# A ring of six gather slots and five weight buffers, where there were seven and three

## The chip, the core and the metric

The kernel runs on one core of a Trainium2 chip. The core has a matrix engine (PE, with its weight loads shown as PEld), a vector engine (DVE), a scalar engine (ACT), a general engine (POOL), which here issues the gathers, and a sequencer (SP), which issues most other transfers; sixteen DMA engines serve the transfers of all of them. The engines run their own instruction lists in order and wait for each other on semaphores. The metric is the time of one execution on the device, in microseconds (us); lower is better.

## The reference

One inference step of a two-layer decoder trunk over a prompt of 512 rows and 8 sample rows of width 1024, all in float32. Layer 0 mixes with a gated short convolution and a dilated attention (with cached keys and values for the sample rows), layer 1 with a causal pooling. Behind each mixer stands the same expert step, and this is where most of the time goes:

```python
def retrieve(hb):
    q = (hb @ wq).astype(jnp.float32).reshape(chunk, PEER_HEADS, 2, PEER_HALF)
    s = jnp.einsum('nhcd,hckd->nhck', q, sk)
    sv, si = lax.top_k(s, PEER_TOPK)
    cand = (sv[:, :, 0, :, None] + sv[:, :, 1, None, :]).reshape(chunk, PEER_HEADS, PEER_TOPK * PEER_TOPK)
    cs, ci = lax.top_k(cand, PEER_TOPK)
    ...
    expert = i1 * N_KEYS + i2
    g = jax.nn.softmax(cs, axis=-1)
    act = jax.nn.gelu(jnp.einsum('nd,nhkd->nhk', hb, u_tab[expert]).astype(jnp.float32), approximate=False)
    return jnp.einsum('nhk,nhkd->nd', (g * act).astype(hb.dtype), v_tab[expert])
```

Each row picks 16 of 16384 experts for each of 8 heads and needs the expert's row of `u_tab` (a dot product) and of `v_tab` (a weighted sum).

## The kernel before

The two tables lie side by side as `peer_uv`, so that one expert is one row of 2048 numbers, 8 KB. One *gather* (line 747) fetches one expert row for each of the 128 rows of a tile: 128 rows of 8 KB, 1 MB. A *task* is one head of one tile, 16 gathers; a layer has 4 tiles of 8 heads and one task for the 8 sample rows with 8 gathers, so 520 gathers a layer and 1040 in all.

The gathers go round a ring of `SLOTS` slots, the tensor `RING`. Gather number `use` lies in slot `use % SLOTS`. Its life has five steps, each on another engine, each in order: POOL waits until the accumulation of gather `use - SLOTS` has freed the slot (`v_freed`) and issues it; the transfer lands (`landed`, one semaphore for each slot); DVE multiplies the first half with the tile's row and sums (`product`, line 1587); ACT makes gelu, gate and a diagonal matrix of the gates (`diagonal`, lines 1198 to 1202; four such matrices, `DIAGS`); PE multiplies the diagonal with the slot's second half into an accumulator (`accumulate`, line 1041, four matmuls), which frees the slot.

Everything else is woven into this loop: the mixers of the second prompt half and of layer 1, the queries (`q`) and scores (`sc`) of the next tiles, the searches for the top 16. `agenda()` gives every such *piece* a place, counted in gathers, by spreading the pieces evenly between given points; PE, ACT and DVE run the pieces of a place right behind the gather of that place. Before the first gather all engines run an *opening* of the pieces needed by then; there, the ring's memory holds the cached keys and values, the subkeys and other things of the first mixer. In the agenda, the dense part is the first: projections, attention and output projection of the second half, then its queries.

The projections (`w_in_ab`, `w_out_ab`, `peer_wq`) come in *chunks* of 128 columns, 512 KB, 4 KB for each partition, into the tensor `WCH` of `NW` buffers. `chunk_list()` numbers them in the order of the pieces. SP loads the first `NW` of them at its start; later, at the place of piece n, it waits until PE has finished that piece (`wait_full`) and loads chunk n + `NW` into the buffer that this frees (line 562). PE waits in `across` (line 796) and `along` (line 807) for the chunk's semaphore. SP's list holds in the same order the norm weights (line 569), the cached keys and values (lines 585 to 587, 573) and the stores, and SP waits in order.

```python
            def gather(tau, k):

                use = first(tau) + k
                if use >= SLOTS:
                    pool.wait_ge(v_freed, use - SLOTS + 1)
```

Of the kernel before, what the change touches and what calls it, by code (L numbers as in the profile page):

```python
# [52 lines left out]
GW = D // NG  # L53
PS = max(POOL_W) - 1
WC = P
NW = 3
BT = T // 2
BN = BT * P
HT_N = BN + B
NB = 5  # L60
ACC_BANKS = (6, 4)
SLOTS = 7
ROW = 2 * D
DVE_LAG = 3
ADD_AT = 3
# [184 lines left out]
def is_sample(tau):  # L250
    return tau % TASKS == T * PH
# [7 lines left out]
def first(tau):  # L259

    return tau * TOP - tau // TASKS * (TOP - PAIRS)
# [57 lines left out]
def build(nc, x_prompt, x_sample, state_conv, state_win_k, state_win_v, state_pool, norm_mix, w_in_ab,  # L319
# [5 lines left out]
    with ctx:  # L325
        def sb(name, shape, dt=f32):
            return ctx.enter_context(nc.sbuf_tensor(name, shape, dt))

        def sem(name):
            return ctx.enter_context(nc.semaphore(name))  # L330
# [5 lines left out]
        SC = sb("SC", [P, T * HC * NK + 2 * NK])  # L336
        RING = sb("RING", [P, SLOTS * ROW])
        WCH = sb("WCH", [P, NW, KD, WC])
        KT = sb("KT", [P, CA, SEQ])
# [121 lines left out]
        sk_loaded = sem("sk_loaded")  # L461
        w_loaded = [sem(f"w_loaded{n}") for n in range(NW)]
        kv_loaded = [sem(f"kv_loaded{n}") for n in range(2)]
# [27 lines left out]
        sexp_ready = sem("sexp_ready")  # L491
        landed = [sem(f"landed{s}") for s in range(SLOTS)]
        ring_cleared = sem("ring_cleared")
# [15 lines left out]
        def wait_full(eng, name):  # L509
            b, use = JOBS[name]  # L510
            eng.wait_ge(bank_full[b], use + 1)
# [26 lines left out]
        def wait_chunk(eng, piece):  # L538
            n = CHUNKS.index(piece)
            eng.wait_ge(w_loaded[n % NW], 16 * (n // NW + 1))  # L540
            return WCH[:, n % NW, :, :]

# [3 lines left out]
        def _(sp):  # L546
# [5 lines left out]
            def load_chunk(n):  # L552
# [7 lines left out]
                else:  # L560
                    src = peer_wq[piece[1], piece[3]]
                sp.dma_start(WCH[:, n % NW, :, :], src).then_inc(w_loaded[n % NW], 16)

# [27 lines left out]
            def front(piece):  # L591
                kind = piece[0]
                if piece in CHUNKS and CHUNKS.index(piece) + NW < len(CHUNKS):
                    wait_full(sp, piece)
# [98 lines left out]
        def _(pool):  # L693
# [47 lines left out]
# [5 lines that stand above are left out]
                at = pidx[:, k:k + 1] if is_sample(tau) else idx[:, tau % SETS, k:k + 1]  # L746
                pool.indirect_dma_start(  # L747
                    rows[:, use % SLOTS, :], None, peer_uv.rearrange("l e n -> (l e) n"),
                    bass.IndirectOffsetOnAxis(ap=at, axis=0),
                ).then_inc(landed[use % SLOTS], 16)  # L750

# [974 lines left out]
```

## Time and profile before

| | |
|---|---|
| median of 3 runs | 3117.82 us (3115.86 to 3122.54) |
| the profiled execution | 3122.88 us, of which the profile's span is 3121.1 us |
| busy in the span | PE 85%, DVE 67%, ACT 41%, POOL 38% |
| the gathers' DMA queue | 87.8% of sixteen DMA engines' span |
| the chain that ended last | 41% in gathers, 32% PE, 8% ACT, 7% DVE |
| first gather issued | 299.6 us after the start |

The profile is one execution. Its busy times are those of each engine; a share of DMA is the mean over the sixteen DMA engines. A group's row gives the source line, the engine, the operation, what it writes and reads, the count, the busy time, the mean of one, and then the engine's idle time just before these instructions with the one that ended it.

### The profile page before, as it was taken

What the parts mean: (1) busy time and instruction counts of PE and PEld (TensorE: products, weight loads), DVE (VectorE), ACT (ScalarE), POOL (GpSimd) and SP (SyncE); (2) the same over time, 40 slices, a digit from 0 to 9 for tenths busy, and PEclk for the clock granted to TensorE, in tenths of its full rate; (3) what the DMA queues carried; (4) which work ended last, traced back from release to release, by engine and by line L of the source; (5) the groups of instructions that cost most, each with busy time, mean ns of one, the idle gap of its engine ahead of it and who ended that gap; (6) DMA issues with size and microseconds to landing.
All of it is one profiled execution on the core that took longest, in us unless ns stands there. A gap on an engine that the chain in (4) does not pass through costs nothing.

```text
span 3121.1 us, 28094 instructions
## 1 busy us (share of the span) xinstructions
PE 2647.9 (85%) x7627; PEld 1310.5 (42%) x7627; DVE 2101.5 (67%) x5113; ACT 1275.5 (41%) x3700; POOL 1172.5 (38%) x1088
## 2 busy tenths in 40 slices
PE   6688989999988887888798978887898977777777
PEld 5456546555544443333344434332344432222222
DVE  3444675678676766687766777777666766677666
ACT  1112343555444343444433344444444444444444
POOL 2000343333443333444343344444344444444442
PEclk9889999999999999999999999998999999999999
DMA  8845999999999999999999999999999999999998
GB/s 304 295 171 207 419 395 398 410 394 396 409 408 420 420 420 387 419 421 421 390 406 411 402 376 414 422 421 385 421 419 420 409 403 416 418 417 410 421 412 344
DMA packets 181215, 1221.28 MB, mean 391 GB/s; under 512 B 21340, under 2 KB 21608, under 8 KB 47033
## 3 DMA queue, kind: packets, MB, share of 16 engines
q0 software_dynamic: 150528, 1124.11, 87.8%
q1 hardware_dynamic: 30529, 95.38, 8.4%
q8 instruction: 61, 1.00, 0.1%
q14 instruction: 97, 0.79, 0.1%
HBM read 1213.68 MB, written 38.37 MB: 401 GB/s over the span
## 4 chain that ended last, share of the span: by engine, by line
DMA 41%; PE 32%; ACT 8%; DVE 7%; issue 3%; POOL 1%; DVEq 0%; ACTq 0%; POOLq 0%
DMA RING<-in_peer_uv,idx 41%; PE PSUM L1041 24%; PE PSUM L796 6%; DVE RING L1587 4%; ACT diag L1202 2%; ACT L1198 2%; ACT gate L1199 1%; ACT L1178 1%; ACT act_h L1198 1%; DVE H L1244 1%; POOL RING L747 1%; PE PSUM L1032 1%; PE PSUM L778 0%; PE PSUM L807 0%; DVE H L1257 0%
## 5 line engine op out<-in xcount | busy, mean ns | idle before, releaser
L1041 PE MATMUL PSUM<-RING,diag 128*128 128x512 f32 (+1 forms) x4160 | 1995.4, 620 | 400.3 <-ACT diag L1202 395.1
L1587 DVE CUSTOM_DVE_ANT_0 RING<-RING,H 128x1024 f32<-128x1024 f32 x1032 | 1264.1, 1225 | 777.1 <-DMA RING<-in_peer_uv,idx 770.5
L747 POOL DMA_INDIRECT RING<-in_peer_uv,idx x1024 | 1130.5, 1104 | 1672.2 <-PE PSUM L1041 1565.8
L1041 PEld LDWEIGHTS PSUM<-RING,diag 128*128 128x128 f32 (+1 forms) x4160 | 754.7, 192 | 1523.0 <-ACT diag L1202 843.7
L1198 ACT ACTIVATE act_h<-dots 128x1 f32<-128x1 f32 x1040 | 207.5, 199 | 1053.6 <-DVE dots L1587 1051.4
L1202 ACT ACTIVATE diag<-ident,gate 128x128 f32<-128x128 f32 x1024 | 411.1, 402 | 34.7 <-PE PSUM L1041 1.2
L796 PE MATMUL PSUM<-HT,WCH 128*128 128x264 f32 (+1 forms) x1664 | 390.6, 389 | 6.5 <-DMA WCH<-in_w_in_ab 5.0
L796 PEld LDWEIGHTS PSUM<-HT,WCH 128*128 128x128 f32 x1664 | 317.3, 193 | 80.4 <-issue 29.7
L1199 ACT ACTIVATE gate<-act_h,ex 128x1 f32<-128x1 f32 x1024 | 301.5, 294 | 33.3
L1086 ACT ACTIVATE YT<-PSUM 128x264 f32<-128x264 f32 (+2 forms) x68 | 27.1, 399 | 245.5 <-PE PSUM L796 234.2
L1198 ACT ACT_TABLE_LOAD x91 | 116.8, 1283 | 4.4 <-DVE dots L1587 2.8
L1587 DVE DVE_READ_ACCUMULATOR2_ANT dots<- 128x1 f32 x1040 | 85.2, 82 | 0.0
L1178 ACT ACT_TABLE_LOAD x66 | 84.7, 1283 | 1.1
L1108 ACT ACTIVATE H<-H,negm 128x128 f32<-128x128 f32 (+3 forms) x32 | 18.0, 561 | 146.5 <-DVE negm L1372 146.5
L778 PE MATMUL PSUM<-ident,H 128*128 128x128 f32 (+1 forms) x200 | 35.6, 304 | 30.9 <-DVE H L1257 23.2
L1086 ACT ACTIVATE HT<-PSUM 128x512 f32<-128x512 f32 (+3 forms) x43 | 21.1, 492 | 98.1 <-PE PSUM L796 73.3
L736 POOL DMA_DIRECT2D out_win_v_sample<-in_state_win_v x8 | 3.9, 492 | 151.4 <-PE PSUM L796 145.8
L796 PE MATMUL PSUM<-YT,WCH 128*128 128x264 f32 (+1 forms) x256 | 59.3, 391 | 0.6 <-DVE YT L1443 0.6
L1032 PEld LDWEIGHTS PSUM<-SKT,YT 128*128 128x128 f32 (+1 forms) x320 | 41.8, 172 | 33.4 <-issue 29.2
L796 PEld LDWEIGHTS PSUM<-YT,WCH 128*128 128x128 f32 x256 | 49.6, 194 | 12.1 <-issue 4.5
L1368 DVE TENSOR_TENSOR H<-PSUM,MASKED 128x128 f32<-128x128 f32 (+3 forms) x32 | 15.6, 488 | 56.6 <-PE PSUM L816 56.2
L1032 PE MATMUL PSUM<-SKT,YT 128*128 128x128 f32 (+1 forms) x320 | 49.6, 278 | 0.0
(189 smaller groups left out, 1439.8 us busy)
## 6 DMA issues: line engine op xcount, KB each, us to landing
WCH<-in_peer_wq SPq DMA_DIRECT2D x64, 512.0 KB, 7.9
WCH<-in_w_in_ab SPq DMA_DIRECT2D x48, 512.0 KB, 7.7
RING<-in_peer_uv,idx POOLq DMA_INDIRECT x1024, 12.5
out_win_k_sample<-in_state_win_k POOLq DMA_DIRECT2D x8, 2046.0 KB, 10.4
out_win_v_sample<-in_state_win_v POOLq DMA_DIRECT2D x8, 2046.0 KB, 9.6
WCH<-in_w_out_ab SPq DMA_DIRECT2D x16, 512.0 KB, 6.9
RING<-in_state_win_k SPq DMA_DIRECT2D x16, 256.0 KB, 8.8
RING<-in_state_win_v SPq DMA_DIRECT2D x16, 256.0 KB, 4.2
```

The costliest lines, as they stand in the source:

```text
L747: pool.indirect_dma_start(rows[:, use % SLOTS, :], None, peer_uv.rearrange("l e n -> (l e) n"), bass.IndirectOffsetOnAxis(ap=at, axis=0),) ...
L778: last = nc.tensor.transpose(out[0:cols, n * width:n * width + rows], src, ident[0:rows, 0:rows])
L796: last = nc.tensor.matmul(out[:, 0:width], w[:, k, :], rows[:, k, 0:width], start=(k == 0), stop=(k == KD - 1))
L1032: last = nc.tensor.matmul(out[0:m, j * P:(j + 1) * P], qp[:, hc % 2, j * P:j * P + m], SKT[:, hc, :], start=True, stop=True)
L1041: last = nc.tensor.matmul(PSUM[0:out_n, accumulator(n) + half, :], diag[:, use % DIAGS, 0:out_n], rows[:, use % SLOTS, D + half * 512:D + ...
L1086: emptied(nc.scalar.activation(out, src, ACT.Copy, scale=scale), name)
L1178: nc.scalar.activation(ex[:, par, :], cs[:, par, :], ACT.Exp, bias=ncs[:, par:par + 1], accum_out=exsum[:, par:par + 1]).then_inc(gates_ex ...
L1198: chain(nc.scalar.activation(act_h[:, st, column], dots[:, st, column], ACT.Gelu))
L1199: chain(nc.scalar.activation(gate[:, st, column], act_h[:, st, column], ACT.Copy, scale=weight))
L1202: nc.scalar.activation(diag[:, use % DIAGS, 0:n], selector, ACT.Copy, scale=gate[:, st, column]).then_inc(diag_ready, 1)
L1244: V.tensor_tensor_reduce(out=Hv[0:n, s, :], in0=X[0:n, s, :], in1=X[0:n, s, :], scale=1.0, scalar=0.0, op0=ALU.mult, op1=ALU.add, accum_ou ...
L1587: V.tensor_tensor_reduce(out=u, in0=u, in1=row, scale=1.0, scalar=0.0, op0=ALU.mult, op1=ALU.add, accum_out=dots[:, tau % SETS, k:k + 1]). ...
```

## The change

```diff
-NW = 3
+NW = 5
 ...
-SLOTS = 7
+SLOTS = 6
```

One slot of `RING` has 2048 numbers for each partition, 8 KB; two chunk buffers of 4 KB take its place, so the memory in use stays the same. `NW` is read by the tensor's shape, by the chunks' semaphores (five instead of three), by `load_chunk`, by the number of chunks loaded at SP's start and by the distance n + `NW`. `SLOTS` is read by the tensor's shape, by the semaphores `landed` (six instead of seven), by `product` and `accumulate` for the place of a gather, and by `gather` for its wait. The uses of the ring's memory in the opening fit into six slots.

The order of the instructions on PE, DVE, ACT and POOL is the same before and after; the numbers of the semaphores and slots alone differ. On SP the chunk loads stand two places earlier among the other transfers. At SP's start (names are written tensor <- read tensor, each row a transfer, x the number in a row):

```order
 L662 DMA X<-in_x_sample 8x1024
 L569 DMA G<-in_norm_mix 128x1024
-L562 DMA WCH<-in_w_in_ab 128x1024 x3
+L562 DMA WCH<-in_w_in_ab 128x1024 x5
 L666 DMA RING<-in_conv_w 12x128
 L667 DMA RING<-in_state_conv 16x512
```

Two more chunks are loaded ahead of the convolution's weights and, behind these, the subkeys and the first cached keys. Later on SP, where the first half's output projection ends and the queries of layer 0 begin, around the load of the norm weights `G`:

```order
 L587 DMA RING<-in_state_win_v 64x512
 L573 DMA RING<-RING 1x16x32
-L562 DMA WCH<-in_w_out_ab 128x1024 x5
-L562 DMA WCH<-in_peer_wq 128x1024 x3
+L562 DMA WCH<-in_w_out_ab 128x1024 x3
+L562 DMA WCH<-in_peer_wq 128x1024 x5
 L569 DMA G<-in_norm_mix 128x1024
 L562 DMA WCH<-in_peer_wq 128x1024 x3
```

Five of the query chunks, not three, are loaded before the norm's weights.

## Rows read from the trace of the kernel before

**Rows 1.** The page: DMA busy share in 40 slices (tenths), and GB/s

```profile
DMA  8845999999999999999999999999999999999998
GB/s 304 295 171 207 419 395 398 410 394 396 409 408 420 420 420 387 419 421 421 390 406 411 402 376 414 422 421 385 421 419 420 409 403 416 418 417 410 421 412 344
```

**Rows 2.** Stretches: length; PE, PEld, DVE, ACT, POOL busy; clock; DMA share; GB/s

```profile
425.00:890.00 465.00, 436.21 (x1458) 247.63 (x1457) 333.24 (x820) 235.29 (x615) 181.55 (x159) 0.97 0.99 400
...
1250.00:1450.00 200.00, 169.19 (x403) 71.67 (x402) 148.81 (x354) 88.57 (x263) 90.38 (x81) 0.96 1.01 421
```

**Rows 3.** The page's groups: product on DVE, gather on POOL

```profile
L1587 DVE CUSTOM_DVE_ANT_0 RING<-RING,H 128x1024 f32<-128x1024 f32 x1032 | 1264.1, 1225 | 777.1 <-DMA RING<-in_peer_uv,idx 770.5
L747 POOL DMA_INDIRECT RING<-in_peer_uv,idx x1024 | 1130.5, 1104 | 1672.2 <-PE PSUM L1041 1565.8
```

**Rows 4.** Timeline, a quiet step: start, us, engine, line, operation, [idle before <-releaser]

```profile
2717.67 1.98 PE L1041 MATMUL PSUM<-RING,diag 128*128 128x512 f32 x4 [0.50 <-ACT diag L1202]
...
2717.86 1.23 DVE L1587 CUSTOM_DVE_ANT_0 RING<-RING,H 128x1024 f32<-128x1024 f32 x1 [0.64 <-DMA RING<-in_peer_uv,idx]
...
2719.69 0.40 ACT L1202 ACTIVATE diag<-ident,gate 128x128 f32<-128x128 f32 x1
2719.93 0.94 POOL L747 DMA_INDIRECT RING<-in_peer_uv,idx  x1 [1.26 <-PE PSUM L1041]
...
2720.15 1.99 PE L1041 MATMUL PSUM<-RING,diag 128*128 128x512 f32 x4 [0.49 <-ACT diag L1202]
2720.35 1.23 DVE L1587 CUSTOM_DVE_ANT_0 RING<-RING,H 128x1024 f32<-128x1024 f32 x1 [0.65 <-DMA RING<-in_peer_uv,idx]
```

**Rows 5.** Line 747, issue to landing, by stretch: 425:890 (two rows), 1250:1450, 2170:2520

```profile
L747 POOL DMA_INDIRECT RING<-in_peer_uv,idx x159: 932/938/1928, 423.8 to 883.3; - x159
...
DMA to landing us min/median/max: 5.4/9.4/13.1
...
DMA to landing us min/median/max: 9.5/12.5/14.2
...
DMA to landing us min/median/max: 8.0/12.5/15.4
```

**Rows 6.** Timeline, a long wait of POOL near 2140 us, and DVE's products

```profile
2131.80 0.94 POOL L747 DMA_INDIRECT RING<-in_peer_uv,idx  x1 [1.55 <-PE PSUM L1041]
2144.27 1.08 POOL L747 DMA_INDIRECT RING<-in_peer_uv,idx  x1 [11.54 <-PE PSUM L1041]
2145.99 1.44 POOL L747 DMA_INDIRECT RING<-in_peer_uv,idx  x1 [0.64 <-PE PSUM L1041]
...
2149.94 1.23 DVE L1587 CUSTOM_DVE_ANT_0 RING<-RING,H 128x1024 f32<-128x1024 f32 x1 [3.23 <-DMA RING<-in_peer_uv,idx]
```

**Rows 7.** Timeline, two more long waits of POOL

```profile
439.49 1.79 POOL L747 DMA_INDIRECT RING<-in_peer_uv,idx  x1 [10.29 <-PE PSUM L1041]
...
1935.66 1.64 POOL L747 DMA_INDIRECT RING<-in_peer_uv,idx  x1 [7.36 <-PE PSUM L1041]
```

**Rows 8.** Timeline, POOL in the dense stretch

```profile
691.38 0.94 POOL L747 DMA_INDIRECT RING<-in_peer_uv,idx  x1 [5.63 <-PE PSUM L1041]
697.63 0.94 POOL L747 DMA_INDIRECT RING<-in_peer_uv,idx  x1 [5.32 <-PE PSUM L1041]
```

**Rows 9.** The chunks' tile after 350 us: engine's idle time before it (us, times); landing

```profile
  issue: 30.9, 126
...
DMA to landing us min/median/max: 3.4/7.9/13.2
```

**Rows 10.** Waits in the opening (us in total, times, longest), and its first stretch

```profile
DVE RING L1404 <- DMA RING<-RING: 32.0, 3, 20.5
...
PE PSUM L796 <- DMA WCH<-in_w_in_ab: 5.0, 2, 3.2
...
PE PSUM L807 <- DMA WCH<-in_w_in_ab: 0.8, 1, 0.8
...
0.00:100.00 100.00, 73.19 (x423) 60.18 (x424) 37.66 (x88) 15.45 (x45) 21.38 (x40) 0.98 0.85 308
```

## The prediction

> **What bounds the kernel now.** I read the page's 40 slices first, then the stretches, then one step of the loop, then the waits. The DMA digits say where the time lies: from the fifth slice to the last but one DMA stands at 9, at 387 to 422 GB/s in most slices [rows 1]. The stretches say it more sharply: cut into eight, 300 us to 3100 us has a DMA share of 0.99 to 1.01, at 400 GB/s (425:890) to 421 GB/s (1250:1450), and POOL, which issues the gathers, is busy under half the time [rows 2]. So the ring of gathers, 1 MB each, is paced by the transfers. The groups say the same from the other side: DVE's product waits 770.5 us for gathers, and POOL waits 1565.8 us for PE to free a slot, that is, it has always a gather ready to go [rows 3].
>
> One quiet step shows the price of a gather: two products start at 2717.86 and 2720.35 us, each after a wait for the transfer: **2.49 us a step**. The same rows give a slot's lap: product start to the end of diag 2.23 us (2717.86 to 2720.09), 0.06 us more to PE's first matmul, PE 1.99 us, and from PE's end (2719.65) to POOL's issue (2719.93) 0.28 us [rows 4]. Issue to landing has a median of 12.5 us in the quiet stretch 1250:1450, but its least value anywhere is 5.4 us [rows 5]; the difference is time spent behind earlier gathers. The shortest lap is therefore 0.28 + 5.4 + 2.23 + 0.06 + 1.99 = 10.0 us. Seven slots give 7 x 2.49 = 17.4 us, so the DMA queue holds 7.4 us of work in reserve; six give 14.9 us and 4.9 us in reserve. Six suffice for an undisturbed ring. The question is what the reserve is used for.
>
> **The change, part by part.** (a) *The slot.* POOL waits for the gather six before, not seven before; no instruction is added or moved on PE, DVE, ACT or POOL. Whenever PE frees no slot for a while, the DMA queue runs dry one gather sooner, so a disturbance costs between nothing (shorter than the reserve of 4.9 us) and 2.49 us (it empties the queue of seven already). What lies behind POOL's wait is only the next gather, in order; behind the late landing stand DVE's product, ACT's gate and PE's accumulation, which have nothing else to hurry.
>
> Long waits first. At 2131.80 POOL issues, then waits 11.54 us for PE, and the next product but one waits 3.23 us for its transfer, at 2149.94: the queue did run dry with seven [rows 6]. There are six such waits over 9 us, the first at 439.49 (10.29 us), the last this one [rows 6, 7]. With one gather less queued, each dry time begins a full step earlier: 6 x 2.49 = **14.9 us**. One wait lies between the two reserves, 7.36 us at 1935.66 [rows 7]; its excess over 4.9 is 2.46, but the queue is not always full, nor always empty at the end: I give this and some smaller ones together **2 us** (0 to 12: in the stretch 2170:2520 landing never falls under 8.0 us, 2.6 us above the least, about the step that is taken away [rows 5], so shorter waits should be covered there).
>
> Then the dense stretch, 425 to 890 us, where PE also computes projections and attention: 159 gathers in 465 us, 2.92 us a step, and a median of only 9.4 us from issue to landing [rows 5]. The reserve there is 9.4 - 5.4 = 4.0 us in the middle; one step taken away leaves 1.1 us. POOL's waits of 5.63 and 5.32 us, one right after the other, show how unevenly PE frees slots here [rows 8]. A lap of six is one shortfall at most: 159 / 6 = 26.5 laps. If half of them fall short, by half a step of 2.49 us, that is 13 x 1.24 = 16 us; the one long wait of this stretch is in the term above, so **15 us**. Ends: nothing, where PE, busy 436.2 of 465 us [rows 2], has enough queued that a late gather finds it still at work; and 26.5 x 2.49 = 66 us, where every lap falls short by a step. PE's backlog and the median speak for a value in the lower part; hence a quarter of the way up.
>
> The Trainium skill (DMA: Bandwidth & Descriptors, Bandwidth) puts a 1 MB transfer issued from GpSimd at 6.15 us of DMA time, to which the issue would come; by it the dense reserve would be some 2.3 us, an estimate from that page, less than a step, so that nearly all 26.5 laps would fall short and the dense term be about 33 us rather than 16. The least landing here, 5.4 us with the issue in it, speaks against it [rows 5]. The same section holds a core's HBM share to about 358 GB/s; by that a dry step would be 2.93 us and the six waits 17.6 us. The trace moves 421 GB/s in the quiet stretch [rows 2], so the row decides.
>
> (b) *The chunks.* The five buffers let SP load five chunks ahead. What they can save is PE's wait for a chunk. After 350 us there is none: PE's idle time before these matmuls is its own issue, and chunks land in 7.9 us in the middle [rows 9]. In the opening there are three, two of 5.0 us together on the projections and one of 0.8 us, 5.8 us in all [rows 10]. PE is the busy engine there, and the chunk that comes late was asked for only when the third before it was done; five ahead should remove all three. Not all of it reaches the end: behind them DVE waits 32.0 us, once 20.5, for rows of the cached keys [rows 10], and those transfers are asked for by SP in the order of the pieces, so they move along only where the queue lets them. I take **-4 us** (-5.8 to +3.4, where the 1 MB more that is loaded at the start, at the 308 GB/s of the first 100 us, delays the keys or the first rows instead [rows 10]). Later the same bytes move, two chunks earlier: nothing on a queue that is full either way.
>
> Sum: 14.9 + 2 + 15 - 4 = 27.9, about **+28 us** on the profiled execution of 3122.9 us (span 3121.1), so 3151. The median of the runs is 3117.8, 5 us below the profiled one; the terms are stretches of the ring, which do not depend on that, so I add them to the median: **3146 us**, 0.9% slower.
>
> **Rivals.** *The reserve was never needed (not slower).* Mechanism: the ring's lateness stays under PE's backlog in the dense stretch, and after each long wait the freed slots come faster than DMA takes them (POOL's issues at 2144.27 and 2145.99 are 1.72 us apart, under 2.49 [rows 6]), so that what is lost at its start is refilled. Then only the opening's 4 to 5.8 us count: 3112 to 3118 us. It decides if the waits of DVE for gathers do not grow. Against it: refilling a queue does not give back time in which DMA stood still, and DMA has a share of 1.00 over such stretches [rows 2]. I give it 0.13, most of it inside the bound of no change.
>
> *The dense stretch becomes the ring's own bound (much slower).* A lap there holds PE's other work too: if laps exceed six steps regularly, nearly every one falls short, and the later stretches in which PE has other work join. Price: the upper end 66, 14.9 for the long waits, up to 12 for the others, less 4 for the opening: +77 to +89, 3195 to 3207 us, and more if the later stretches lose more than 12. It decides where the median of issue to landing, 9.4 us, falls to 6 us or under. For it: the reserve's middle would be 1.1 us. Against it: the busy PE absorbs. I give it 0.15.
>
> *The opening turns worse.* The 16 copies of the cache and the chunks share DMA, and the wait of 20.5 us for keys [rows 10] could grow by several us. It would add 5 to 10 us to the forecast; it is inside its range.
>
> **How the numbers follow.** Forecast 0.72 (3122 to 3190), not slower 0.13, much slower 0.15. A measurement of this kernel tells 0.2%, 6 us, from no change. Of the 0.13 I put 0.04 on faster (under 3112) and 0.09 on same; the forecast's lower edge adds 0.03 to same: faster 0.04, same 0.12, slower 0.84. The range runs from 3118 (long waits at half price, nothing in the dense stretch and the opening's gain in full make 3119.5) to 3200 (into the third case): outside are a tenth below and a tenth above.
>
> **What would show it.** DVE's wait for gathers grows by about 25 us and the issue-to-landing medians fall by about a step everywhere (12.5 to 10, 9.4 to under 7); the six long waits stay as long or are longer, and the dry time behind each is 2.5 us longer. The stretch 425:890 grows by 10 to 20 us, the last one from 2520 to 3100 by almost nothing. In the opening the three waits for chunks are gone, and the first gather is issued some 4 us earlier than before. Wrong would be: a quiet step over 2.49 us, since then six slots do not cover the lap; or the late stretches growing as much as the dense one, since then the reserve does something that I have not seen, such as evening out the sixteen engines.

## The result

| | before | after |
|---|---|---|
| median | 3118.02 us (3115.86 to 3122.54, 4 runs) | 3163.24 us (3159.25 to 3169.61, 4 runs) |
| span of the profiled execution | 3121.1 us | 3162.3 us |
| first gather issued | 299.6 us | 292.1 us |

The kernel became slower: the ratio is 1.0137, with a 95% interval of 1.0117 to 1.0158. The predicted 3146 us was 17 us too low; the range of 3118 to 3200 us holds the time.

The page of after, DMA share in 40 slices and GB/s (it answers to [rows 1]):

```profile
DMA  8956999989999999999999999999999999999998
GB/s 320 312 181 224 405 379 405 390 350 372 375 396 419 420 420 383 416 421 420 375 405 397 403 365 402 421 416 372 413 416 412 400 394 414 421 414 415 414 422 353
```

Look at the eighth to the twelfth slice, the dense stretch. Before, they stood at 394 to 410 GB/s; now they read 390, 350, 372, 375 and 396, and the ninth DMA digit is an 8. The last third hardly differs.

Stretches of after, with the columns of [rows 2]: length; PE, PEld, DVE, ACT, POOL busy; granted clock; DMA share; GB/s.

```profile
425.00:890.00 465.00, 426.89 (x1414) 243.78 (x1415) 312.24 (x774) 225.53 (x589) 168.29 (x149) 0.96 0.95 378
1250.00:1450.00 200.00, 161.48 (x389) 67.97 (x390) 148.60 (x353) 87.80 (x260) 89.19 (x77) 0.97 0.98 404
```

In 425:890 there are 149 gathers where there were 159, and DMA's share fell from 0.99 to 0.95. That 1250:1450 has 77 gathers in place of 81 means little: a long wait of 10.6 us now ends at 1260 us, inside this stretch, where it ended at 1237 before.

The groups of the page of after (they answer to [rows 3]):

```profile
L1587 DVE CUSTOM_DVE_ANT_0 RING<-RING,H 128x1024 f32<-128x1024 f32 x1032 | 1264.7, 1226 | 830.0 <-DMA RING<-in_peer_uv,idx 823.5
...
L747 POOL DMA_INDIRECT RING<-in_peer_uv,idx x1024 | 1132.6, 1106 | 1726.0 <-PE PSUM L1041 1622.1
```

DVE's wait for gathers grew by 53 us, POOL's wait for slots by 56 us; the work itself did not change. Issue to landing of line 747 in after, in 425:890, 1250:1450 and 2170:2520 (it answers to [rows 5]):

```profile
L747 POOL DMA_INDIRECT RING<-in_peer_uv,idx x149: 932/938/1962, 435.6 to 888.1; - x149
...
DMA to landing us min/median/max: 5.4/8.7/12.6
...
DMA to landing us min/median/max: 5.7/10.1/12.6
...
DMA to landing us min/median/max: 5.6/10.2/12.3
```

The quiet medians fell by about a step, from 12.5 to 10.1 and 10.2. The dense one fell by 0.7 us only.

**Where the 41.2 us are.** The two profiled spans differ by 41.2 us, the medians by 45.2. I compared the starts of DVE's products, number by number, in the two traces. Each line is the growth of the time between two products, or between the span's start and the first one; the numbers are worked out from the starts. Each long wait has a piece of 20 products around it (41 to 61, 201 to 221, 321 to 341, 421 to 441, 541 to 561, 661 to 681).

| piece | predicted | measured |
|---|---|---|
| start to the first product | -4 | -5.7 |
| the pieces around the six long waits | +14.9 | +19.4 (3.7, 2.6, 2.2, 3.7, 4.4, 2.8) |
| dense, product 61 to 201 (407.1 to 428.4 us) | +15 | +21.3 |
| all the others | +2 | +6.2 |
| sum | +27.9 | +41.2 |

Three of the last line's pieces carry it: the first 40 products (+1.1), 561 to 661 (+2.0) and 681 to 817 (+2.5). From product 817 to 1031 the ring lost 0.7 us in 542, and after that nothing.

The dense stretch on POOL, timeline of after (it answers to [rows 8]; the columns are those of [rows 4]):

```profile
699.00 0.94 POOL L747 DMA_INDIRECT RING<-in_peer_uv,idx  x1 [7.11 <-PE PSUM L1041]
704.38 0.94 POOL L747 DMA_INDIRECT RING<-in_peer_uv,idx  x1 [4.45 <-PE PSUM L1041]
706.10 0.94 POOL L747 DMA_INDIRECT RING<-in_peer_uv,idx  x1 [0.78 <-PE PSUM L1041]
707.81 0.97 POOL L747 DMA_INDIRECT RING<-in_peer_uv,idx  x1 [0.77 <-PE PSUM L1041]
709.53 0.94 POOL L747 DMA_INDIRECT RING<-in_peer_uv,idx  x1 [0.75 <-PE PSUM L1041]
718.26 1.05 POOL L747 DMA_INDIRECT RING<-in_peer_uv,idx  x1 [7.80 <-PE PSUM L1041]
```

Slots come free in bursts: four gathers some 1.7 us apart, then nothing for 8.7 us. Counted over the 62nd to the 210th gather, waits of POOL over 6 us were 1 before and are 7 now, the long wait near 900 us among them both times.

The last of the six long waits, POOL and then DVE, timeline of after (it answers to [rows 6]):

```profile
2166.95 0.94 POOL L747 DMA_INDIRECT RING<-in_peer_uv,idx  x1 [1.55 <-PE PSUM L1041]
2179.46 1.05 POOL L747 DMA_INDIRECT RING<-in_peer_uv,idx  x1 [11.57 <-PE PSUM L1041]
2181.85 0.94 POOL L747 DMA_INDIRECT RING<-in_peer_uv,idx  x1 [1.34 <-PE PSUM L1041]
...
2178.47 1.22 DVE L1587 CUSTOM_DVE_ANT_0 RING<-RING,H 128x1024 f32<-128x1024 f32 x1
2185.20 1.23 DVE L1587 CUSTOM_DVE_ANT_0 RING<-RING,H 128x1024 f32<-128x1024 f32 x1 [4.68 <-DMA RING<-in_peer_uv,idx]
```

POOL's wait has its old length, 11.57 us after 11.54; the other five differ by 1.0 us at most. Behind it DVE's first wait is now 4.68 us, where it was 3.23; with the waits right after it DVE stands still for 9.5 us in four waits, where it was 7.4 in three. In the opening, the waits (us in total, times, longest) and the first stretch of after answer to [rows 10]:

```profile
DVE RING L1404 <- DMA RING<-RING: 25.5, 4, 10.7
...
PE PSUM L807 <- DMA WCH<-in_w_in_ab: 1.0, 1, 1.0
...
0.00:100.00 100.00, 78.22 (x431) 65.07 (x432) 40.14 (x93) 15.87 (x46) 21.39 (x40) 0.97 0.93 334
```

PE's waits for chunks went from 5.8 to 1.0 us, the wait for the cached keys from 32.0 to 25.5, and the first 100 us move 334 GB/s in place of 308.

### The profile page after: what moved, and what is told of

Its sections match the earlier page's. It is cut to its first block, busy times and chain, and to the rows that moved or that the text cites. A ratio compares the mean times of both kernels' runs of the same rounds, so it can differ in the third digit from the quotient of the medians.

```text
span 3162.3 us, 28094 instructions
## 1 busy us (share of the span) xinstructions
PE 2661.8 (84%) x7627; PEld 1317.4 (42%) x7627; DVE 2102.4 (66%) x5113; ACT 1278.3 (40%) x3700; POOL 1174.3 (37%) x1088
## 4 chain that ended last, share of the span: by engine, by line
DMA 39%; PE 31%; ACT 9%; DVE 9%; issue 3%; POOL 1%; DVEq 0%; ACTq 0%; POOLq 0%
DMA RING<-in_peer_uv,idx 39%; PE PSUM L1041 22%; PE PSUM L796 7%; DVE RING L1587 5%; ACT diag L1202 2%; ACT L1198 2%; ACT gate L1199 2%; ACT L1178 1%; ACT act_h L1198 1%; POOL RING L747 1%; DVE H L1244 1%; PE PSUM L1032 1%; DMA RING<-in_peer_uv,pidx 1%; PE PSUM L778 0%; PE PSUM L807 0%
## 5 line engine op out<-in xcount | busy, mean ns | idle before, releaser
L1086 ACT ACTIVATE HT<-PSUM 128x512 f32<-128x512 f32 (+3 forms) x43 | 21.1, 491 | 92.6 <-PE PSUM L796 68.4
L778 PEld LDWEIGHTS PSUM<-ident,H 128*128 128x128 f32 (+1 forms) x200 | 25.6, 160 | 62.9 <-issue 35.7
## 6 DMA issues: line engine op xcount, KB each, us to landing
RING<-in_peer_uv,idx POOLq DMA_INDIRECT x1024, 10.2
```

The lines of the kernel that those rows point to most:

```text
L778: last = nc.tensor.transpose(out[0:cols, n * width:n * width + rows], src, ident[0:rows, 0:rows])
L1086: emptied(nc.scalar.activation(out, src, ACT.Copy, scale=scale), name)
```

## The experiments

**The two parts apart.** slot_only gives the slot up and leaves three chunk buffers. open5 keeps seven slots and puts two extra chunk buffers into the ring's memory, until the first half's output projection is done.

```diff
 slot_only:
-SLOTS = 7
+SLOTS = 6
 open5:
 NW = 3
+XW = 2
+XBASE = 10240
...
+    cut = chunks.index(("wo", 0, KD - 1)) + 1
...
+        open_to = NW + XW if n < cut else NW
+        at = min(range(open_to), key=lambda b: holds.get(b, -1))
...
+            o = XBASE + (at - NW) * KD * WC
+            return RING[:, o:o + KD * WC].rearrange("p (k n) -> p k n", k=KD)
```

> Six slots with the old three chunk buffers: the first part of the change alone. If the ring's loss is the slot's alone and the opening's gain the buffers' alone, the first gather is issued at 299.6 us (+-1.5) as before, three waits of PE for chunks stay (about 6 us), the ring behind it takes some 48 us longer than with seven slots, and the time is 3118 + 48 = 3166 us (3160 to 3172), a few us above the changed kernel. If the two extra buffers also hurt the ring, by loads that crowd the gathers in the dense stretch, the slot alone costs less: under 3155 us, with 425:890 nearly as before.

> Seven slots, and five chunk buffers up to the output projection of the first half, of which two lie in ring memory that the opening does not use; three from there on: the second part of the change alone, where its gain was seen. If the buffers' gain is the opening's waits for chunks, the first gather is issued some 7 us earlier, at 292 to 294 us, the ring takes what it takes before, and the time is 3111 us (3108 to 3114). The rival: the start of the ring gives it back (the changed kernel took 5.8 us longer than before for its first 48 gathers), then 3116 to 3119 us.

slot_only took 3174.83 us beside 3124.58 us of before in the same session, ratio 1.0151 (1.0129 to 1.0173): +50 us. open5 took 3118.09 us beside the same 3124.58, ratio 0.9978 (0.9964 to 0.9993): -6.5 us. Their sum, +44, is the change's own +45. The slot alone makes the loss. The two differences are near the 48 and 7 us that I expected; the times that I gave with them, 3166 and 3111 us, went by the 3118 us of another session. The first gather of slot_only, expected at 299.6 us, went out at 307.9 in its profile, which is of the longest of its four runs. In open5 the dense piece took 406.8 us (407.1 before) and the first gather went out at 291.6 us, so its gain lies in the opening, and the sum leaves nothing that could be told from noise for what five buffers do later in after.

**How long a lap is.** With five and with four slots the ring should become its own bound, and a quiet step times the slots is then the lap. The ring's memory stays large enough for its uses in the opening.

```diff
 five_slots:
-SLOTS = 7
+SLOTS = 5
 four_slots:
-SLOTS = 7
+SLOTS = 4
...
-        RING = sb("RING", [P, SLOTS * ROW])
+        RING = sb("RING", [P, 7 * ROW])
 both:
-        rows = RING[:, :].rearrange("p (s n) -> p s n", n=ROW)
+        rows = RING[:, 0:SLOTS * ROW].rearrange("p (s n) -> p s n", n=ROW)
```

> Five slots, three chunk buffers. If a slot's undisturbed lap is 10.0 us, five slots give 5 x 2.49 = 12.4 us, a reserve of 2.4 us: the quiet last stretch (2520:3100 of before) keeps its step of 2.5 to 2.6 us, while most waits of POOL in the dense stretch now empty the queue: 60 to 130 us more than six slots, 3225 to 3300 us. If instead the slots are needed to even out the sixteen DMA engines, the quiet stretch slows too, its step to 2.65 us or more.

> Four slots in the memory of seven, three chunk buffers. Four slots give 9.96 us, just the undisturbed lap of 10.0 us: the quiet step becomes the lap divided by four, 2.5 to 2.75 us, and there is no reserve left, so every wait of POOL for PE costs in full: 3380 to 3560 us. If the lap is really shorter than 10.0 us (some of the 5.4 us from issue to landing still being queue), the quiet step stays at 2.5; if longer, it is above 2.75 us.

They took 3431.01 and 3897.18 us, one run each, far beyond what I expected of both. Line 747 in the quiet end of the kernel, first of before (2530:3000), then five_slots (2820:3300), then four_slots (3200:3750); the numbers behind the count are the instruction's own ns and the first and last start:

```profile
L747 POOL DMA_INDIRECT RING<-in_peer_uv,idx x182: 932/936/1976, 2533.2 to 2997.1; - x182
...
DMA to landing us min/median/max: 10.2/12.7/19.5
...
L747 POOL DMA_INDIRECT RING<-in_peer_uv,idx x178: 932/936/1977, 2822.0 to 3298.2; - x178
...
DMA to landing us min/median/max: 5.3/8.5/10.5
...
L747 POOL DMA_INDIRECT RING<-in_peer_uv,idx x178: 935/939/1986, 3201.3 to 3749.4; - x178
...
DMA to landing us min/median/max: 5.4/7.7/10.0
```

With four slots a step is 548.1 / 177 = 3.10 us, so a lap is 12.4 us. It adds up from parts, too: 0.28 + 7.7 + 2.23 + 0.06 + 1.99 = 12.3. The landing that belongs in the sum is the median with a short queue, 7.7 us, not the least, 5.4. By this measure the lap of 10.0 us in the prediction was 2.4 us too short; at 2.49 us a step the reserve is 17.4 - 12.4 = 5.0 us with seven slots and 2.5 us with six, not 7.4 and 4.9. Five slots, 5 x 2.49 = 12.5 us, would just hold an even lap: a step there is 476.2 / 177 = 2.69 us, where the same count gives 463.9 / 181 = 2.56 for before.

Why the landing in so short a ring is 7.7 us is not settled. It still holds time behind other gathers: in before, the first gather behind each of the six long waits landed in 5.6 to 6.8 us. And the 2.69 us are also what I had expected (2.65 or more) if the slots were needed to even out the sixteen DMA engines; no run here tells that apart from a lap that is too long.

**What makes the dense stretch lose 21 us?** The prediction took PE's work there as the cover of a late gather, and the trace also allowed PE's work as the cause, or the chunk loads, or the attention of the second half, which goes from PE to DVE to ACT and back between the gathers. Three pairs leave one of them out, each with seven and with six slots. First PE's load: the second half's projections with two of eight steps of the sum.

```diff
-SLOTS = 7
+SLOTS = 6
...
-                for k in range(KD):
+                deep = 2 if piece[0] in ("p", "wo") and piece[1] == 1 else KD
+                for k in range(deep):
...
-                    for k in range(KD):
+                    deep = 2 if piece[1] == 1 else KD
+                    for k in range(deep):
```

> Seven slots, three chunk buffers; PE computes the projections of the second prompt half with two of eight steps of the sum (the chunks are loaded as before), so about 77 us of PE work, in the dense stretch, is left out. The stretch is then bound by transfers alone (159 gathers and some 45 chunks, about 454 of its 465 us): 3105 to 3115 us. It is the base for the next run.

> The same with six slots. If the dense stretch costs six slots 25 us because PE's other work holds slots, the lighter PE leaves 10 us or less of these between gathers 60 and 204, and the whole difference to the run with seven and light PE is 25 to 35 us. If the chunks' transfers among the gathers are the cause, it stays at 20 to 25 us there, and 45 to 50 us in all.

They took 3116.49 and 3169.99 us, ratios 0.9979 (0.9966 to 0.9991) and 1.0150 (1.0129 to 1.0172) to before, and differ by 53.5 us, more than either branch gave. The stretch 425:890 of light_seven, then of light_six:

```profile
425.00:890.00 465.00, 378.05 (x1045) 175.48 (x1043) 335.11 (x824) 239.73 (x615) 170.45 (x160) 0.95 0.99 403
...
425.00:890.00 465.00, 370.32 (x989) 171.52 (x987) 315.99 (x786) 230.40 (x590) 164.08 (x153) 0.94 0.95 382
```

PE is busy 58 us less than in [rows 2], and the sixth slot's loss stands: the dense piece goes from 403.2 to 424.3 us, +21.1. The expectations count to product 205, which takes in the start of the next long wait; so counted, the loss is 24.9 us from before to after and 24.3 in this pair. PE's load is neither the cause nor the cover. Next the same pair with only the quarter of those chunks loaded that is read:

```diff
-                sp.dma_start(WCH[:, n % NW, :, :], src).then_inc(w_loaded[n % NW], 16)
+                deep = 2 if piece[0] in ("p", "v", "wo") and piece[1] == 1 else KD
+                sp.dma_start(WCH[:, n % NW, 0:deep, :], src[:, 0:deep, :]).then_inc(w_loaded[n % NW], 16)
```

> Seven slots; the light PE of before, and of the second half's projection chunks only the quarter that it reads is loaded: 32 loads of 128 KB instead of 512 KB, 12.6 MB less, about 30 us of DMA at 420 GB/s. From the 61st to the 205th product: 380 to 400 us, against 413 us with whole chunks. It is the base for the next run.

> The same with six slots. If the chunk loads among the gathers are the cause of the dense stretch's loss, six slots now take at most 8 us longer than seven from the 61st to the 205th product. If it is the attention's round trips, 20 to 30 us stay, or more, since a faster transfer leaves a gather less time before the next.

They took 3091.78 and 3149.48 us, one run each, beside 3128.53 of before, one run in the same session. The bytes count for both (the dense piece of seven slots is 20.8 us shorter than in light_seven), but the loss stays: 382.4 to 407.3 us, +24.9 (+29.1 to product 205). Then the attention; its pieces keep their places and do nothing, and three waits for its results, not shown here, go with them.

```diff
-            out.append(((kind[0], b, kind[1]), 1))
+            out.append((("void", kind[0], kind[1]), 1))
...
-            out.append((("attend", b, m), 0.9))
-            out.append((("exp", b, m + 1), 0.9))
+            out.append((("void", "attend", m), 0.9))
+            out.append((("void", "exp", m + 1), 0.9))
...
-            out.append((("count", b, m + 1), 0.9))
+            out.append((("void", "count", m + 1), 0.9))
```

> Seven slots, three chunk buffers; the attention of the second prompt half is left out on all engines (scores, exponentials, counts, weighted sums), its places in the order stay empty. From the 61st to the 205th product, where it lay, before took 417 us; without it transfers alone bound the stretch: 395 to 410 us. It is the base for the next run.

> The same with six slots. If the attention's round trips between PE, DVE and ACT are what holds the slots in the dense stretch, six slots now take at most 8 us longer than seven from the 61st to the 205th product, where the changed kernel took 25 us longer than before and the light pair 24. If chunk loads among the gathers are the cause, or any of the pieces alike, 15 to 25 us stay.

They took 3118.54 and 3147.84 us, one run each in that session, and here the dense loss is gone: 399.1 to 399.9 us, +0.8 (+3.0 to product 205). The gathers of noattend_seven and then noattend_six in 425:890 (the line has another number there):

```profile
L746 POOL DMA_INDIRECT RING<-in_peer_uv,idx x162: 932/938/1972, 424.9 to 888.8; - x162
...
DMA to landing us min/median/max: 5.5/12.5/15.4
...
L746 POOL DMA_INDIRECT RING<-in_peer_uv,idx x158: 932/937/1977, 425.3 to 889.0; - x158
...
DMA to landing us min/median/max: 5.3/10.3/13.1
```

Without attention the dense stretch looks like the quiet ones: 12.5 us with seven slots, 10.3 with six. All pairs in one table, in us; the last column adds the six pieces around the long waits.

| pair | dense, first | dense, second | difference | six long waits |
|---|---|---|---|---|
| before, after | 407.1 | 428.4 | +21.3 | +19.4 |
| before, slot_only | 407.1 | 433.6 | +26.5 | +20.8 |
| light_seven, light_six | 403.2 | 424.3 | +21.1 | +19.7 |
| fewbytes_seven, fewbytes_six | 382.4 | 407.3 | +24.9 | +18.5 |
| noattend_seven, noattend_six | 399.1 | 399.9 | +0.8 | +22.8 |
| seven_lean, eight_slots | 410.8 | 406.3 | -4.5 | -13.3 |

How far do two profiles differ by themselves? Between before and open5, both with seven slots, the dense piece differs by under 0.5 us and the six long waits together by 0.6; seven_lean, with seven slots too, is 3.7 us above before in the dense piece. The table's dense losses of 21 to 27 us stand clear of that; its -4.5 us hardly does.

The losses also lie where the attention runs. Its sixteen exponentials start between 563.5 and 798.6 us in after, and of the 21.3 us the products 101 to 181, from 599 to 848 us, carry 20.7. The other pairs with attention have 19 to 24 us there. The pair without it has 3.1, and a long wait of POOL, 11.6 us with seven slots and 11.5 with six, lies in this very piece.

The trace of after has a place that shows how attention can hold slots. ACT, then DVE, timeline of after:

```profile
729.85 1.28 ACT L1108 ACT_TABLE_LOAD   x1
735.29 0.72 ACT L1108 ACTIVATE H<-H,negm 128x512 f32<-128x512 f32 x1 [4.16 <-DVE negm L1372]
736.03 1.28 ACT L1198 ACT_TABLE_LOAD   x1
737.33 0.20 ACT L1198 ACTIVATE act_h<-dots 128x1 f32<-128x1 f32 x1
...
738.20 0.19 ACT L1198 ACTIVATE act_h<-dots 128x1 f32<-128x1 f32 x1
...
728.50 1.23 DVE L1587 CUSTOM_DVE_ANT_0 RING<-RING,H 128x1024 f32<-128x1024 f32 x1
...
731.65 1.23 DVE L1587 CUSTOM_DVE_ANT_0 RING<-RING,H 128x1024 f32<-128x1024 f32 x1 [0.59 <-DMA RING<-in_peer_uv,idx]
...
733.66 0.69 DVE L1368 TENSOR_TENSOR H<-PSUM,MASKED 128x512 f32<-128x512 f32 x1
734.38 0.69 DVE L1371 TENSOR_REDUCE negm<-H 128x1 f32<-128x512 f32 x1
735.10 0.15 DVE L1372 TENSOR_SCALAR negm<-negm 128x1 f32<-128x1 f32 x1
```

Counted in order, the gelu at 737.33 belongs to the product of 728.50, which ended at 729.73, and the one at 738.20 to the product of 731.65, which ended at 732.88. ACT stood in order at the attention's exponential: it loaded the exponential's table, waited 4.16 us for DVE's maximum, and loaded the gelu's table again. The maximum in turn stands on DVE behind a product that waits for a gather, here for 0.59 us, and behind DVE's other work. So a late gather can delay the maximum, that delays gates of gathers that have landed, their slots come free late, and the next gathers are late. That this circle is the way the loss builds up is argued from these rows, and in this place most of ACT's wait is DVE's own work and not the gather; shown is that the attention has to be there for the loss. Which of its steps, on PE, DVE or ACT, makes it was not told apart.

**An eighth slot, and more.** If six long waits pay for a missing slot, an eighth should give some of that back. seven_lean is the control: two chunk buffers, three more in the ring's memory during the opening, no table of masks and one scratch tensor laid over another. The placing of the chunks is that of open5; it and the copy that takes the place of the masked addition are not shown. The maximum is then taken over all scores; the weights at the masked places are zero by `COUNT` all the same, so the result is the same as long as no masked score stands so far above the others that their exponentials vanish. eight_slots uses the memory for a slot.

```diff
-NW = 3
+NW = 2
+XW = 3
...
-        MASKED = sb("MASKED", [P, T, P])
...
-        onehot = sb("onehot", [P, 2, TOP, TOP])
+        onehot = W[:, 0:2 * TOP * TOP].rearrange("p (c a b) -> p c a b", c=2, a=TOP)
...
 eight_slots alone:
-SLOTS = 7
+SLOTS = 8
```

> Seven slots, five chunk buffers in the opening (three of them in ring memory) and only two behind it; the attention's maximum is taken over the unmasked scores and the masked table's memory is freed, the one-hot table lies in the search's scratch memory. It is the control for eight slots. If two buffers are enough in the ring (chunks land in 7.9 us in the middle, and in the dense stretch one is needed about every 9 us), the time is that of the run with five buffers in the opening: 3110 us (3106 to 3116). If PE waits for chunks there, 425:890 grows by 10 us or more: over 3118 us.

> The control with eight slots instead of seven, in the memory so freed. If a slot is worth a step in each dry time, the seven waits of POOL over 7 us lose up to 2.5 to 3.5 us each and the dense stretch a few us more: 15 to 28 us less than the control, 3082 to 3096 us, with the late quiet stretch unchanged. If seven slots already fill the queue wherever it can be filled (DMA share 0.99 to 1.01 before), the eighth gives nothing beyond the control: 3105 to 3114 us.

seven_lean took 3119.24 us beside 3124.09 of before, ratio 0.9988 (0.9976 to 1.0000); eight_slots 3104.23 us (3102.24 to 3108.17), ratio 0.9942 (0.9928 to 0.9955). Of the kernels that leave no work out it is the fastest, 15 us under its control, the low edge of the 15 to 28 us that I expected; after, in another session, was 59 us slower. The profiled spans of the two differ by 23.0 us, 8.2 of them before the first product and 14.8 in the ring. The table's last row says where: 13.3 us at the long waits and 4.5 in the dense stretch, which is little more than such profiles differ by, with 3.0 lost elsewhere. The times that I gave, 3110 for the control and 3082 to 3096 us, were both too low; the control has no wait of PE for a chunk after 300 us. Issue to landing of eight_slots in 1250:1450:

```profile
DMA to landing us min/median/max: 12.3/15.2/16.3
```

The median is one more step above the 12.5 of seven slots, and eight_slots with its two late chunk buffers has no wait of PE for a chunk after 300 us either.

## Why the prediction was right, and where it was off

**Right: the reading.** The ring is paced by transfers, a quiet step does not change (542.5 us after 541.9 for 214 gathers), the reserve is what a slot buys, and the loss falls at the long waits and in the dense stretch. The quiet medians fell by a step, the six long waits kept their lengths, the late stretch lost next to nothing, and the five buffers gave some 6 us in the opening. The rival *not slower* fell: DVE's wait for gathers grew by 53 us. The rival *much slower* fell too: the dense median fell to 8.7 us and not to 6, and the stretch lost 21.3 us and not 66. But the range held the time by its width: the three terms of the ring all came out too small, by 15.0 us together, and the opening gave back 1.7 us more than its term.

**The lap** was mis-sized: 10.0 us, and 12.4 measured with four slots. The step that failed is taking the least landing, 5.4 us, for the landing of a ring with a short queue; the median there is 7.7. By this measure every reserve was 2.4 us too large. In the dense stretch, with 7.7 us in place of 5.4, the 9.4 us of [rows 5] are a reserve of 1.7 us and not of 4.0, less than the step that is given up; the median fell to 8.7 us only, and not "under 7". By the 6.15 us of the Trainium skill (DMA: Bandwidth & Descriptors, Bandwidth) I had an estimate of 33 us for this stretch; the 21.3 us measured lie nearer to the row's 15, and the pair without attention, with its +0.8, bears out the working of neither. Nor does the trace of before show the Trainium skill's 6.15 us: behind the long waits a gather landed in 5.6 to 6.8 us with its issue, where 6.15 us with an issue of 0.94 would make 7.1. The same section of the Trainium skill gives the 358 GB/s, which I had weighed too, as a core's share when both cores of the pair stream; here one core runs, and the quiet stretch 1250:1450 moved 421 GB/s before and 404 after.

**The dense term**, 15 us, measured 21.3. Its cover, PE's backlog, is none: with PE 58 us less busy the term is the same. The 26.5 laps with half of them short by half a step gave the right order by luck, for the cause is not in their working: it is the attention, whose removal alone takes the loss away.

**The long waits**, 14.9 us, measured 19.4, and 18.5 to 22.8 in the other pairs: 3.1 to 3.8 us each, above the step of 2.49 that I had called their upper end. An eighth slot gives back 2.2 us at each. That the queue runs dry earlier by one step explains 2.49; why the rest is lost is not settled. Slower landings behind the dry queue are not it: from before to after the first gather behind a wait landed 1.2 us later at the first of the six, and between 0.2 us earlier and 0.3 later at the others.

**The smaller terms.** 2 us measured 6.2, within the 0 to 12 that I gave; a reserve of 2.5 us would let shorter waits through than one of 4.9, but no run tested that. The opening, -4, measured -5.7 between the two profiles and -6.5 by open5's median. A profile says little here: the first gather goes out between 293.9 and 307.9 us in the profiles with three buffers, and between 289.7 and 297.9 in those with five.

## What to carry to other kernels

A ring's reserve is the slots times the step, less the lap, and the lap must be taken with the landing time of a short queue, best from a run with a ring too small, not with the least landing of a trace. What a slot is worth is read where the reserve is used up: at long waits of the issuing engine, and where other work between the gathers, here the attention, makes slots come free unevenly, however free the transfers look on average. Buffers that only the opening needs can lie in memory that the main loop uses later, so that nothing has to be given up for them.

## What the runs showed of the hardware

From its issue, a 1 MB gather lands in the middle of a quiet stretch after 7.7 us with four in the ring, 8.5 with five, 10.2 with six (after, 2170:2520), 12.5 with seven and 15.2 with eight. From six on, a slot adds about a step of queueing; below, it adds less, and with four and five the middle stays 2 us and more above the least of the stretch, 5.4 and 5.3 us. I had not expected that. With three chunk buffers, in one session, the slots make 3125 us (seven), 3175 (six), 3431 (five, one run) and 3897 us (four, one run).
